# Differential attention in an encoder layer: row sums spread by split bf16 matmuls, reciprocals on ScalarE

### What does this kernel compute?

```python
s = jnp.einsum('bqhcd,bkhcd->bhcqk', qi, k).astype(jnp.float32) * scale
pr = jax.nn.softmax(s, axis=-1)
a = pr[:, :, 0] - lam * pr[:, :, 1]
o = jnp.einsum('bhqk,bkhd->bqhd', a.astype(v.dtype), v)
o = rms_norm(o, g_subln) * (1.0 - lambda_init)    # per head
...
h = h + mix @ w_out[i]
h = h + conv_glu_ffn(rms_norm(h, g_ffn[i]), ...)
```

### What does the change do?

The row sums (read from PSUM) and the squares of the sub-norm are split into three bf16 parts by VectorE, and three bf16 matmuls into the same bank, with a bf16 selecting matrix, take the place of one float32 matmul. The reciprocal on VectorE becomes Ln and Exp with scale -1 on ScalarE. In the output projection that runs inside attention the squares move from GpSimd to ScalarE and their sum to VectorE. Some buffers move.

```diff
-        selw = [V(carve(512), F32, 128) for _ in range(2)]
+        selw = [V(carve(256), BF16, 128) for _ in range(2)]
...
-        SS, R0, R1 = [V(ZR + i * 1368, F32, NB) for i in range(3)]
-        Q2 = V(ZRO, F32, NB)
-        hsq = V(ZRO + 1376, F32, NB)
+        R0, R1, RM = [V(ZR + i * 1368, F32, NB) for i in range(3)]
+        S3 = [V(ZRO + i * 684, BF16, NB) for i in range(3)]
+        RS = V(ZRO + 2752, F32, NB)
+        hsq = V(ZQ, F32, NB)
...
             if kt == 15:
                 x = (k // 16) % 2
                 cpy(XO[x], ps[:, 4:6, 0:NB], [Rb[4], Rb[5]], [R_XO[x]])
-                cpy(SS, ps[:, 6, 0:NB], [Rb[6]], [R_ss])
+                split3(ps[:, 6, 0:NB], [Rb[6]])
+
+        def split3(src, rr):
+
+            cpy(S3[0], src, rr, [R_s3])
+            tt(RS, src, S3[0], ALU.subtract, rr + [R_s3], [R_rs])
+            cpy(S3[1], RS, [R_rs], [R_s3])
+            tt(S3[2], RS, S3[1], ALU.subtract, [R_rs], [R_s3])
+
+        def sum3(w):
+            for i in range(3):
+                pe(ps[:, 7, 0:NB], w, S3[i], i == 0, i == 2, [R_s3, R_c], [Rb[7]], i == 2)
 
         def post_a(u, c):
             R, Rr = ((R0, R_r0), (R1, R_r1))[c]
-            pe(ps[:, 7, 0:NB], selw[c], SS, True, True, [R_ss, R_c], [Rb[7]], True)
-            P.op("dve", lambda e: e.reciprocal(out=R, in_=ps[:, 7, 0:NB]), reads=[Rb[7]], writes=[Rr])
+            sum3(selw[c])
+            act(R, ps[:, 7, 0:NB], AF.Ln, [Rb[7]], [Rr])
+            act(R, R, AF.Exp, [], [Rr], scale=-1.0)
...
                 tt(o, o, R, ALU.add, [Rr], [R_XO[x]])
-                tt(Q2, o, o, ALU.mult, [R_XO[x]], [R_q2])
+                tt(RM, o, o, ALU.mult, [R_XO[x]], [R_rm])
+                split3(RM, [R_rm])
...
-            pe(ps[:, 7, 0:NB], onesf, Q2, True, True, [R_q2, R_c], [Rb[7]], True)
+            sum3(onesb)
...
                             if j == 0:
-                                tt(ha, hd, hd, ALU.mult, [R_h[j][b]], [R_hacc[b]], "pool")
+                                act(ha, hd, AF.Square, [R_h[j][b]], [R_hacc[b]])
                             else:
-                                tt(hsq, hd, hd, ALU.mult, [R_h[j][b]], [R_hsq], "pool")
-                                tt(ha, ha, hsq, ALU.add, [R_hsq], [R_hacc[b]], "pool")
+                                act(hsq, hd, AF.Square, [R_h[j][b]], [R_hsq])
+                                tt(ha, ha, hsq, ALU.add, [R_hsq], [R_hacc[b]])
```

More of the change, by code:

```diff
@@ L271, in build_nc @@
         stat = V(carve(512), F32, 128)
-        cosT = V(carve(512), F32, 16, 8)
+        ZQ = carve(512)
+        cosT = V(ZQ, F32, 16, 8)
         sinT = V(carve(512), F32, 16, 8)
@@ L973, in build_nc @@
             P.inherit(r, R_KS)
-        R_ss, R_r0, R_r1, R_q2, R_hsq = [Reg() for _ in range(5)]
-        for r in (R_ss, R_r0, R_r1):
+        R_s3, R_r0, R_r1, R_rm, R_rs, R_hsq = [Reg() for _ in range(6)]
+        for r in (R_r0, R_r1, R_rm):
             P.inherit(r, R_rown)
-        for r in (R_q2, R_hsq):
+        P.inherit(R_hsq, [R_ang] + R_rep)
+        for r in (R_s3, R_rs):
             P.inherit(r, [R_bn] + R_roth + R_RQ[2:] + R_SPT)
@@ L1100, in build_nc @@
         hacc2 = R1
-        hq = [SS, R0]
-        R_hq = [R_ss, R_r0]
+        hq = [RM, R0]
+        R_hq = [R_rm, R_r0]
         def late(j, hd):
@@ L1118, in ffn_rstd @@
         def ffn_rstd():
-            P.inherit(R_rf, [R_q2, R_hsq])
+            P.inherit(R_rf, [R_s3, R_rs])
             for b in range(3):
@@ L1133, in build_nc @@
             P.inherit(r, R_P)
-        P.inherit(R_ta[0], [R_ss, R_r0, R_r1])
+        P.inherit(R_ta[0], [R_rm, R_r0, R_r1])
         P.inherit(R_ta[1], R_XO)
```

### What did one profiled run look like?

One profiled execution on the slowest core, in us unless ns is written; L12 is line 12 of the kernel. 1 busy time (PEld: TensorE's weight loads), 2 busy tenths in 40 slices (PEclk: granted clock), 3 DMA queues, 4 the chain that ended last, 5 costly groups with the idle time before them and its releaser, 6 DMA issues.

```text
span 2234.9 us, 30452 instructions; the slowest of 8 cores (2220.2 to 2234.9 us)
## 1 busy us (share of the span) xinstructions
PE 2003.4 (90%) x11704; PEld 1034.5 (46%) x11704; DVE 994.5 (45%) x1047; ACT 680.1 (30%) x855; POOL 206.0 (9%) x334
## 2 busy tenths in 40 slices
PE   3679999998888888888799999999999999999991
PEld 1334445553333333333456665466664466644440
DVE  4333202244554333343346664146662166643565
ACT  4233011103764444444342221012220022233441
POOL 0000000000001211111110000000000000000002
PEclk9789899999999999998899999999999999999995
DMA  7466354467001222222484444444444446444313
GB/s 182 90 168 140 63 94 76 76 109 193 2 1 29 41 46 38 39 48 39 74 141 76 77 76 72 79 78 76 76 73 74 80 77 103 71 75 82 67 29 150
DMA packets 57022, 177.74 MB, mean 80 GB/s; under 512 B 9776, under 2 KB 10032, under 8 KB 56752
## 3 DMA queue, kind: packets, MB, share of 16 engines
q0 software_dynamic: 37296, 133.97, 36.0%
q1 hardware_dynamic: 19584, 41.82, 5.9%
HBM read 295.03 MB, written 8.39 MB: 136 GB/s over the span
## 4 chain that ended last, share of the span: by engine, by line
PE 82%; DVE 8%; DMA 3%; issue 3%; ACT 2%; SPq 2%; DVEq 0%; ACTq 0%; POOLq 0%
PE ps L334 82%; DVE big L1016 4%; ACT big L337 2%; DVE big L340 2%; SPq L559 1%; DMA big<-xo 1%; DVE big L349 1%; DMA big<-wup 1%; DVE big L352 1%; DVE big L343 0%; DMA big<-pos 0%; DMA big<-xa 0%; DVEq L170 0%; DMA big<-big 0%; ACT L337 0%
## 5 line engine op out<-in xcount | busy, mean ns | idle before, releaser
L334 PE MATMUL ps<-big 128*128 128x342 bf16 (+4 forms) x11704 | 2003.4, 338 | 193.3 <-ACT big L337 69.0
L334 PEld LDWEIGHTS ps<-big 128*128 128x128 bf16 (+2 forms) x11704 | 1034.5, 100 | 1160.6 <-issue 498.5
L337 ACT ACTIVATE big<-big 128x1024 f32<-128x1024 f32 (+11 forms) x413 | 369.1, 916 | 979.5 <-DVE big L340 721.7
L337 ACT ACTIVATE big<-ps 128x684 bf16<-128x684 f32 x384 | 270.0, 738 | 297.8 <-PE ps L334 297.7
L343 DVE SCALAR_TENSOR_TENSOR big<-big 128x1024 f32<-128x1024 f32 (+2 forms) x226 | 254.2, 1125 | 172.5 <-ACT big L337 160.6
L340 DVE TENSOR_TENSOR big<-ps,big 128x1026 f32<-128x1026 f32 (+6 forms) x173 | 199.5, 1157 | 291.7 <-PE ps L334 235.8
L340 DVE TENSOR_TENSOR big<-big 128x342 f32<-128x342 f32 (+8 forms) x259 | 238.9, 926 | 115.2 <-ACT big L337 96.7
L340 DVE TENSOR_TENSOR big<-big,ps 128x342 f32<-128x342 f32 (+1 forms) x96 | 83.1, 866 | 291.6 <-PE ps L334 291.6
L1016 DVE RECIPROCAL big<-ps 128x342 f32<-128x342 f32 x48 | 110.2, 2296 | 48.7 <-PE ps L334 48.6
L401 POOL DMA_DIRECT2D big<-wup x88 | 46.5, 528 | 538.9 <-PE ps L334 515.9
L337 ACT ACTIVATE big<-ps,big 128x512 bf16<-128x512 f32 x50 | 34.3, 686 | 202.2 <-PE ps L334 202.2
(11 more groups left out here) (26 smaller groups left out, 45.4 us busy)
## 6 DMA issues: line engine op xcount, KB each, us to landing
big<-wup POOLq DMA_DIRECT2D x88, 512.0 KB, 5.1
big<-wo POOLq DMA_DIRECT2D x48, 512.0 KB, 5.2
big<-xa SPq DMA_DIRECT2D x32, 512.0 KB, 8.6
big<-wdn POOLq DMA_DIRECT2D x32, 480.0 KB, 5.0
big<-xo SPq DMA_DIRECT2D x16, 512.0 KB, 7.9
big<-wk POOLq DMA_DIRECT2D x16, 512.0 KB, 7.8
big<-wv POOLq DMA_DIRECT2D x16, 512.0 KB, 12.7
big<-wg POOLq DMA_DIRECT2D x16, 512.0 KB, 5.1
```

The source lines that it names most:

```text
L334: P.op("pe", lambda e: e.matmul(out, lhsT=lhsT, rhs=rhs, start=start, stop=stop), reads=reads, writes=writes, inc=inc)
L337: P.op("act", lambda e: e.activation(out=out, in_=in_, func=func, **kw), reads=reads, writes=writes)
```

### What were the times without the change?

| | before |
|---|---|
| median of 3 runs | 2236.0 us (2235.36 to 2237.15) |
| profiled execution | 2236.43 us, span of the slowest core 2234.9 us |
| spans of the 8 cores | 2220.2 to 2234.9 us |
| TensorE matmul busy | 2003.4 us, 90% of the span |
| VectorE, ScalarE, GpSimd busy | 994.5, 680.1, 206.0 us |
| mean granted TensorE clock | 0.955 on the slowest core |
| chain that ended last | TensorE 82%, VectorE 8%, of it the reciprocals 4% |
| the 48 reciprocals | 110.2 us busy, 2296 ns each, 547.7 to 1087.4 us; TensorE waited 64.3 us for them |

### Did it help?

Faster: a run takes 2.8% less time than it did.

The kernel after takes 2172.3 us, 0.972 times the time before (95% interval 0.969 to 0.974), 63 us less. Two of its four executions, in which the cores of one die ran at a lower clock, are left out of this.

What follows compares the result with a forecast made beforehand. TensorE was taken as the bound, held up in attention by row-sum post-processing sharing bank 7. Plain units gain nothing and fifteen out-projection units 2.2 us each, 33 us: 2236 - 33 = 2203 us, range 2172 to 2240.

Steps and rivals of the forecast that it cites:

- the sum for the fifteen units with out-projection work: Attention units with out-projection: less waiting, cheaper matmuls and half the low clock's cost give 2.2 us each, 33 us.
- nothing on balance: The eight or nine plain units, those without out-projection work, were expected to gain or lose nothing overall.
- a slight delay: Split's three VectorE operations, about 0.45 us each, delay the addition to h; ScalarE's Square and the exponentials wait.
- The feared way to slower: In-order ScalarE queue holds scores back 2 us more per unit, clock unchanged: 2266 us; chance of slower 0.25.

### Why the prediction had the direction right and the gain too small

**The outcome.** The forecast was a gain of 33 us, to 2203 us with a range from 2172 to 2240 us. The kernel after takes 2172.3 us, 63 us less than before, at the very end of that range. That it still lies inside is luck, since two errors offset each other: the reciprocals gave 85 us, more than forecast, and the split, taken for a gain of 18 us, took 22 us back.

**The main cause.** The gain comes from the reciprocals alone. On VectorE one took 2.30 us and held PSUM bank 7, which the next spread (the matmul that puts a row sum on all partitions) and the out-projection needed. On ScalarE Ln and Exp take 0.46 and 0.49 us, and the bank is free after the Ln. With only this step made, the kernel took 2150.3 us (0.959 of before). With everything but this step it took 2279.0 us (1.017). A VectorE copy ahead of the reciprocal, which lengthens VectorE's work and frees the bank sooner, gave 2197.1 us (0.980): 23.4 against 26.3 us for each unit with out-projection work, where TensorE waited for the bank, but 18.6 against 17.3 us for each plain unit, one without that work. The Trainium skill, "ScalarE: Activation LUTs", section "What it computes", sends the reader to VectorE for a reciprocal, because ScalarE's own Reciprocal function has accuracy issues. Ln and Exp are another way to it, at 0.95 us against 2.30 us here.

**Which step was off: the sum for the fifteen units with out-projection work.** The prediction said that each would gain 2.2 us: about 1 us of waiting, 0.4 to 0.8 us from the matmuls, and half of the 2 us that the low clock cost. These terms add up to 2.4 to 2.8 us, so the sum was also added wrongly. Measured from sub-norm to sub-norm, 15 of these units took 394.3 us before (677.33 to 1071.64) and 330.2 us after (680.33 to 1010.53), 26.3 and 22.0 us each, a gain of 4.3 us, and 64 us for all of them. The waiting and the clock were both taken too small.

- The waits in one such unit were 1.06 + 2.30 us for the reciprocals and 1.00 us for ScalarE, 4.36 us, and are 0.85 + 0.66 + 1.00 = 2.51 us: a gain of 1.85 us, not 1.
- The matmuls gained somewhat less than the 0.25 us per spread that was forecast. A float32 spread is 20.2 us / 24 = 0.84 us busy at full clock (with the reciprocals alone changed, 550 to 686 us). Three bf16 matmuls at 61.9 us / 277 each are 0.67 us, 0.17 us less. At the end of attention, where a spread stands alone, it takes 0.81 us as float32 and 0.60 us as three bf16 matmuls, 0.21 us less. So a unit of three spreads gains 0.5 to 0.6 us, and all 24 units 12 to 15 us. The Trainium skill, "FP8 and Floating Point Precision", section "TensorE Precision Notes", gives a true float32 matmul four passes; the traces agree nearly, 0.84 us against 0.22 us being a factor of 3.8.

With the reciprocals alone changed, 550 to 686 us and then one line from the end of attention:

```profile
L334 PE MATMUL ps<-big 128*128 128x342 bf16 x277 | 61.9, 313 | 1.9 <-DVE big L352 1.5 <-ACT big L337 0.4
L334 PE MATMUL ps<-big 128*128 128x342 f32 x48 | 20.2, 503 | 0.0
...
1004.21 0.81 PE L334 MATMUL ps<-big 128*128 128x342 f32 x2 [0.76 <-DVE big L340]
```

The same place in the kernel after:

```profile
1024.39 0.60 PE L336 MATMUL ps<-big 128*128 128x342 bf16 x3 [0.76 <-DVE big L342]
```

- The clock: the remainder, 4.3 - 1.85 - 0.5 = 1.9 us per unit, came back whole and not by half. In the kernel before the clock fell from 2.4 to 1.2 GHz in the 2.30 us wait (848.83 to 851.13 in this unit) and rose again about 6 us into the matmuls behind it:

```profile
847.80:850.00 2.20, 1.03 (x4) 0.33 (x4) 1.75 (x2) 0.74 (x1) 0.00 (x0) 1.00 0.22 45
850.00:851.00 1.00, 0.00 (x0) 0.00 (x0) 0.98 (x1) 0.00 (x0) 0.00 (x0) 0.67 0.00 0
851.00:857.00 6.00, 5.87 (x24) 2.15 (x25) 1.61 (x3) 1.44 (x2) 0.00 (x0) 0.50 0.00 0
858.00:863.00 5.00, 5.00 (x36) 1.73 (x34) 1.02 (x2) 2.76 (x5) 2.27 (x3) 1.00 0.35 57
```

The Trainium skill, "TensorE: Matmul & The Clock Gate", section "What's actually happening", says that the throttled clock is the default and that activity releases it; these rows agree. The 64 matmuls behind that wait took 11.99 us, and with the reciprocals alone changed 9.35 us, at a granted clock of 1.00 throughout. In the kernel after, the stretch from 800 to 900 us has 1.00 against 0.90 before. In the kernel with the copy, units with equal waits differ by 1.5 us where the clock is 0.93 and 1.00, which prices the clock apart from the wait. Why the clock is 0.93 in some of those units and 1.00 in others stays open.

**The plain units: "nothing on balance" was nearly right, by cancellation.** Most take 17.5 us against 17.3 us before; the mean of seven is 17.8 us, because two took 18.8 and 17.9 us (in the longer, 30 matmuls took 5.66 us at a granted clock of 0.71 that take 4.26 us in other units). With the reciprocals alone they take 16.6 us. What cancels there is the reciprocal's wait of 1.06 us and the 0.5 us that the matmuls save on one side, and on the other about 1.3 us per unit of new waits for the split (10.3 us in 7.75 units) and 0.5 us more of waits for ScalarE (11.8 against 8.0 us from 550 to 686 us).

**The split was taken for a gain and is a loss.** Its place in the forecast was 18 us saved in the matmuls, with three more VectorE operations per unit and a slight delay from them. Adding the split to the kernel with the reciprocals alone raised the time from 2150.3 to 2172.1 us (with the squares on GpSimd in both). The squares of the sub-norm are split as well, with four more operations, which the forecast left out. The matmuls save 12 to 15 us, and the chain of copy, cast, subtraction, cast and subtraction (from 615.25 to 618.24 us in one plain unit, against 1.29 us for the two copies) makes TensorE wait. In plain units it waits for the next unit's use of bank 6, for the first spread and again for the sub-norm's spread. In the other units the split delays VectorE's addition to h, which reads bank 7, and the first spread waits 0.85 us for that bank. The forecast saw this delay, but only as one for ScalarE. At the end of attention, where little work is left to cover them, the same chains stand: from the last out-projection unit's sub-norm to the last one it took 16.8 us with the reciprocals alone and 21.3 us with the full change.

**The feared way to slower** was ScalarE's queue: Ln, Exp and the Squares were to hold the scores back by 2 us more per unit, to 2266 us. It is there but small. In the out-projection stretch TensorE's wait for ScalarE rose from 4.0 to 7.3 us per 100 us, nearly all of it the 0.66 us per unit for the Ln that stands in the reciprocal's place; in plain units it rose by 0.5 us per unit. The Squares cost nothing: with them back on GpSimd the kernel took 2172.1 us.

### What carries over to other kernels?

Price an operation that reads PSUM by how long it keeps the bank from TensorE, and not only by its own engine's load; a short first operation that frees the bank can pay although it lengthens the chain. Here it paid in the units where TensorE waited for the bank (26.3 to 23.4 us) and cost in those where TensorE waited for the end of the chain (17.3 to 18.6 us). When a change takes away a wait ahead of TensorE, look at the granted clock of that stretch too: the clock can return as much as the wait itself. Of a change with several parts, run the parts apart, since a faster matmul can cost more in the operations that prepare its operands than it saves.

### What did the runs show that was not expected?

With the split and the reciprocal both on VectorE the kernel was slower than before (2279.0 us), and the granted clock of the plain units fell from 0.98 to 0.89, though no wait there was over 1.9 us. In the kernel with the copy, the same waits of 1.00 and 1.69 us per unit went with a granted clock of 0.93 in some units and of 1.00 in others.
